# Two gated networks in four parts, with seven block products for most pairs of tiles

## What was changed

`SevenFFN` moves ahead of the first FFN and also takes the first two, each in four parts of eight pairs. The first six pairs of the first part stay plain, the other 26 pairs use the seven products. For these FFNs (`taps == 2`) the value branch is convolved as well, from a copy in SBUF (`m.v`), and the product of gate and value goes to SBUF (`act_raw`, in the place that its low part then takes) instead of back to its PSUM bank; VectorE subtracts the high part there. GpSimd takes the value weight's low half first, then the gate weight's. Down projections of eight blocks a tile have one weight unit a tile and are added up over four parts. The third and fourth FFN keep their two parts; for them names of places and a semaphore change.

```diff
+    *((f"f0_{_s}{_a}", 16 if _s == "up" else 8, 1024) for _a in range(4) for _s in ("up", "dn")),
...
+        gelu_places = Places(0, 8, BIG + 16 * KB, (BIG + 8 * KB, BIG + 24 * KB), BIG + 32 * KB, BIG + 48 * KB, BIG + 64 * KB,
+                             (BIG + 76 * KB, BIG + 80 * KB, BIG + 84 * KB),
+                             h_sums + [(M_, M_ + 4 * KB, M_ + 8 * KB, M_ + 12 * KB)])
...
-        ffn0 = FFN(0, (16, 16), "gelu", "ffn1_0", ffn_pre0)
...
+        ffn0 = SevenFFN(0, (8, 8, 8, 8), "gelu", "ffn1_0", ffn_pre0)
...
+            def apart(self, a, j):
+
+                return self.taps == 2 and self.seven(a, j)
...
+            def act_p7(self, act, a, j):
+                m_p7.wait(act, self.n(a, j) + 1)
+                if self.apart(a, j - 2):
+                    act.wait_ge(self.cv, self.v0 + 2 * (j + self.prev[a] - 1))
+                act.activation(self.m.v[:, j % 2, 256:512], self.gz(a, j)[0], ACT.Copy).then_inc(r_p7.sem, 1)
...
+                if self.taps == 2:
+                    act.wait_ge(self.u, 2 * i + 2)
+                    act.activation(self.up[a].bank(2 * j + 1)[:], self.value(a, j), ACT.Identity, bias=self.prm_col(c, 7),
+                                   scale=self.prm_col(c, 6)).then_inc(self.tap, 1)
...
+                def low_v():
+                    s_uv.wait(pool, n + 1)
+                    pool.wait_ge(hi_done, u + 2)
+                    pool.tensor_tensor(wlo[:, v, 512:1024], raw[:, v, 512:1024], whi[:, v, 512:1024].bitcast(F32),
+                                       ALU.subtract).then_inc(v_lo.sem, 1)
+
+                if self.taps == 2:
+                    low_v()
+                    low_g()
...
+                s_two.wait(dve, n + 1)
+                dve.tensor_tensor(self.m.sy[q][:, 512:1024], raw[:, g, 512:1024], self.m.sy[q][:, 0:512], ALU.subtract)                    .then_inc(s_four.sem, 1)
...
+            def conv(self, dve, a, j):
+                c = j + self.prev[a]
+                for v in range(self.taps):
+                    dst, src = self.up[a].bank(2 * j + v), self.value(a, j) if v else self.m.tg[:, j % 2, :]
...
+            def gated(self, dve, a, j):
+                up, b = self.up[a], self.up[a].bank(2 * j + 1)[:]
+                dve.wait_ge(self.u, 2 * self.index(a, j) + 2)
+                if self.taps == 2:
+                    dve.wait_ge(self.cv, self.v0 + 2 * (j + self.prev[a]) + 2)
+                up.freed(dve, 2 * j)
+                dve.tensor_tensor(self.m.act_raw[:, j, :] if self.apart(a, j) else b, self.m.tg[:, j % 2, :], b, ALU.mult)                    .then_inc(self.prod, 1)
+
+            def low(self, eng, a, j):
+                up = self.up[a]
+                eng.wait_ge(self.hi, self.index(a, j) + 1)
+                src = self.m.act_raw[:, j, :] if self.apart(a, j) else up.bank(2 * j + 1)[:]
+                eng.tensor_tensor(self.m.act_lo[:, j, :], src, self.m.act_hi[:, j, :].bitcast(F32),
+                                  ALU.subtract).then_inc(up.free(2 * j + 1), 1)
...
+                    for j in range(first, last + 1):
+                        if j < last:
+                            self.sums(dve, a, j + 1)
+                        if j >= 2 and j - 2 >= first - 1:
+                            self.gated(dve, a, j - 2)
+                        if j > first:
+                            self.c21(dve, a, j - 1)
+                        if j < last:
+                            self.low_v(dve, a, j + 1)
+                        if j >= 2 and j - 2 >= first - 1:
+                            self.low(dve, a, j - 2)
+                        if j > first:
+                            self.c11_c12_c22(dve, a, j - 1)
+                        if j < last:
+                            self.low_u(dve, a, j + 1)
+                        if j:
+                            self.conv(dve, a, j - 1)
```

More of the change, by code:

```diff
@@ L69 @@
           "uqr": ("uq", 4), "uqn": ("uq", 0)}
+QUARTER = {f"f{_f}_{_s}{_a}": (f"f{_f}_{_s}{_a // 2}", 16 * (_a % 2) if _s == "up" else _a % 2, 1 if _s == "up" else 2)
+           for _f in range(2) for _a in range(4) for _s in ("up", "dn")}
 FIRST = (0, 2, 5, 8)
@@ L76 @@
     ("ssd_dt", 1, 1024), ("ssd_xbc", 24, 1024), ("ssd_z", 16, 1024), ("ssd_out", 16, 1024),
-    ("f0_up0", 32, 1024), ("f0_dn0", 16, 1024), ("f0_up1", 32, 1024), ("f0_dn1", 16, 1024),
+    *((f"f0_{_s}{_a}", 16 if _s == "up" else 8, 1024) for _a in range(4) for _s in ("up", "dn")),
     *LRU_ORDER, ("lru_out", 16, 640),
-    ("f1_up0", 32, 1024), ("f1_dn0", 16, 1024), ("f1_up1", 32, 1024), ("f1_dn1", 16, 1024),
+    *((f"f1_{_s}{_a}", 16 if _s == "up" else 8, 1024) for _a in range(4) for _s in ("up", "dn")),
     ("ev_in", 20, 1024), ("glu", 2, 1024), ("ev_out", 8, 1024),
@@ L95 @@
     ("ssd_dt", 1, 1, 1), ("ssd_xbc", 24, 1, 1), ("ssd_z", 16, 1, 1), ("ssd_out", 8, 2, 1),
-    ("f0_up0", 32, 1, 1), ("f0_dn0", 8, 2, 1), ("f0_up1", 32, 1, 1), ("f0_dn1", 8, 2, 1),
+    *((f"f0_{_s}{_a}", 16 if _s == "up" else 8, 1, 1) for _a in range(4) for _s in ("up", "dn")),
     *((_n, 4, 1, 4) if _n[4] == "g" else (_n, _k, 1, 1) for _n, _k, _ in LRU_ORDER), ("lru_out", 8, 2, 1),
-    ("f1_up0", 32, 1, 1), ("f1_dn0", 8, 2, 1), ("f1_up1", 32, 1, 1), ("f1_dn1", 8, 2, 1),
+    *((f"f1_{_s}{_a}", 16 if _s == "up" else 8, 1, 1) for _a in range(4) for _s in ("up", "dn")),
     ("ev_in", 20, 1, 1), ("glu", 4, 1, 2), ("ev_out", 8, 1, 1),
@@ L103 @@
 ]
-WIDE = {"ev_in", "od_in", *(f"f{f}_up{a}" for f in range(4) for a in range(2))}
+WIDE = {"ev_in", "od_in", *(f"f{f}_up{a}" for f in range(4) for a in range(4))}
 PART0, UNIT_END, PLACE, USED = {}, [], {}, {}
@@ L205, in build_program @@
         tv = at("tv", BIG + 68 * KB, [P, 2, T])
[L207 to L226, removed]
+        class Places:
+            def __init__(self, f, tiles, act_lo, xs, t_hi, t_lo, b_hi, b_lo, sums):
+                self.act_hi = at(f"w{f}_act_hi", BIG, [P, tiles, T], F32R)
+                self.act_lo = at(f"w{f}_act_lo", act_lo, [P, tiles, T], F32R)
+                self.act_raw = at(f"w{f}_act_raw", act_lo, [P, tiles, T])
+                self.xs = [at(f"w{f}_xs{n}", o, [P, 4, T]) for n, o in enumerate(xs)]
+                self.t_hi = at(f"w{f}_t_hi", t_hi, [P, 4, 4, 256], F32R)
+                self.t_lo = at(f"w{f}_t_lo", t_lo, [P, 4, 4, 256], F32R)
+                self.t = at(f"w{f}_t", t_lo, [P, 4, 4, 256])
+                self.b_hi = at(f"w{f}_b_hi", b_hi, [P, 3, 4, 256], F32R)
+                self.b_lo = [at(f"w{f}_b_lo{n}", o, [P, 4, 256], F32R) for n, o in enumerate(b_lo)]
+                self.v = at(f"w{f}_v", place["nacc"], [P, 2, T])
+                self.tg = at(f"w{f}_tg", place["sqg"], [P, 2, T])
+                self.sx_lo = [at(f"w{f}_sx_lo{n}", o[0], [P, 1024], F32R) for n, o in enumerate(sums)]
+                self.sx_hi = [at(f"w{f}_sx_hi{n}", o[1], [P, 1024], F32R) for n, o in enumerate(sums)]
+                self.sy = [at(f"w{f}_sy{n}", o[2], [P, 1024]) for n, o in enumerate(sums)]
+                self.sy_lo = [at(f"w{f}_sy_lo{n}", o[2], [P, 1024], F32R) for n, o in enumerate(sums)]
+                self.sy_hi = [at(f"w{f}_sy_hi{n}", o[3], [P, 1024], F32R) for n, o in enumerate(sums)]
@@ new lines, in build_program @@
+        h_sums = [(H_ + o, H_ + o + 8 * KB, H_ + o + 16 * KB, H_ + o + 24 * KB) for o in (0, 4 * KB)]
+        silu_places = Places(2, 12, BIG + 24 * KB, (BIG + 8 * KB, BIG + 32 * KB), BIG + 48 * KB, BIG + 64 * KB, M_,
+                             (M_ + 12 * KB, BIG + 80 * KB, BIG + 84 * KB),
+                             h_sums + [(BIG + 16 * KB, BIG + 20 * KB, BIG + 40 * KB, BIG + 44 * KB)])
+        gelu_places = Places(0, 8, BIG + 16 * KB, (BIG + 8 * KB, BIG + 24 * KB), BIG + 32 * KB, BIG + 48 * KB, BIG + 64 * KB,
+                             (BIG + 76 * KB, BIG + 80 * KB, BIG + 84 * KB),
+                             h_sums + [(M_, M_ + 4 * KB, M_ + 8 * KB, M_ + 12 * KB)])
@@ L228, in build_program @@
+        plain_v = [at("plain_v0", place["nacc"], [P, T]), at("plain_v1", BIG + 14 * KB, [P, T])]
         zr = at("zr", place["zr"], [P, T])
@@ L487, in build_program @@
         KS = {"ssd_out": (8, 8), "lru_out": (5, 5), **{f"lru_g{g}": (1,) for g in range(5)}, "glu": (4,), "uqr": (3,), "uqn": (3,), "uk": (2,), "uv": (2,),
-              "f0_dn0": (8, 8), "f0_dn1": (8, 8), "f1_dn0": (8, 8), "f1_dn1": (8, 8),
               "f2_dn0": (6, 6), "f2_dn1": (5, 5), "f3_dn0": (6, 6), "f3_dn1": (5, 5)}
@@ L750, in __init__ @@
                 self.f, self.pairs, self.kind, self.prm, self.norm = f, pairs, kind, prm, pre_norm
-                self.up = [stage[f"f{f}_up{a}"] for a in range(2)]
-                self.dn = [stage[f"f{f}_dn{a}"] for a in range(2)]
+                self.up = [stage[f"f{f}_up{a}"] for a in range(len(pairs))]
+                self.dn = [stage[f"f{f}_dn{a}"] for a in range(len(pairs))]
                 self.u, self.tap, self.c1, self.cv, self.prod, self.hi = ffn_sems
@@ L755, in __init__ @@
```

(29 more changed lines are left out.)

915 lines of the change are left out of this document (456 added, 459 removed).

## The computation

```python
def conv_ffn(u, w_up, conv_w, conv_b, w_down):
    hcv = causal_dwconv(u @ w_up, conv_w, conv_b)
    g = hcv[..., :D_FF]
    v = hcv[..., D_FF:]
    return ((jax.nn.gelu(g.astype(jnp.float32)) * v.astype(jnp.float32)).astype(u.dtype) @ w_down).astype(u.dtype)
```

## Where the time went without the edit

| | us |
|---|---|
| median of 3 runs | 2872.73 |
| lowest, highest | 2872.41, 2875.05 |
| the profiled execution's own time | 2874.93 |
| its span in the trace | 2873.2 |
| TensorE (PE) busy | 2807.9 (98%) |
| VectorE (DVE) busy | 1470.5 (51%) |
| ScalarE (ACT) busy | 1341.9 (47%) |
| GpSimd (POOL) busy | 1466.5 (51%) |

### One profiled run, no edit

The page is one execution under the profiler, slowest core; times in us unless marked ns, Lnnn a source line. Parts: engine busy times, 40 slices in busy tenths (PEclk is TensorE's granted clock), DMA queues, the critical chain, the costliest instruction groups (busy, mean ns, idle before and its releaser), DMA issues.

```text
span 2873.2 us, 36612 instructions
## 1 busy us (share of the span) xinstructions
PE 2807.9 (98%) x14415; PEld 2362.7 (82%) x14415; DVE 1470.5 (51%) x2151; ACT 1341.9 (47%) x2009; POOL 1466.5 (51%) x812
## 2 busy tenths in 40 slices
PE   9999999999999999999999999799999999999998
PEld 7877778888888887888888878678989878789897
DVE  6767525522550593653155146746728556376372
ACT  6446535422442683643244244635536455455362
POOL 5435555444445577544444548426646642375553
PEclk9999999999999999999999999999999999999999
DMA  4211223333333233233333333022333322132332
GB/s 147 83 58 59 67 80 103 95 96 98 100 95 96 77 92 92 88 96 96 97 100 96 96 88 110 8 71 92 94 112 101 98 85 70 59 103 86 109 97 85
DMA packets 88906, 256.97 MB, mean 89 GB/s; under 512 B 17440, under 2 KB 22688, under 8 KB 88736
## 3 DMA queue, kind: packets, MB, share of 16 engines
q1 hardware_dynamic: 77600, 252.14, 28.9%
q10 hardware_dynamic: 11136, 2.49, 0.5%
HBM read 248.30 MB, written 2.10 MB: 87 GB/s over the span
## 4 chain that ended last, share of the span: by engine, by line
PE 86%; DVE 7%; ACT 3%; issue 2%; DMA 1%; POOL 0%; DVEq 0%; SPq 0%; ACTq 0%; POOLq 0%
PE bank L440 19%; PE bank L442 19%; PE bank L441 19%; PE bank L1851 3%; PE bank L1852 3%; PE bank L1853 3%; PE bank L472 1%; PE bank L477 1%; PE bank L473 1%; PE bank L996 1%; PE bank L997 1%; PE bank L998 1%; DVE bank L1370 1%; PE bank L1929 1%; PE bank L1930 1%
## 5 line engine op out<-in xcount | busy, mean ns | idle before, releaser
L3457 POOL TENSOR_TENSOR wlo<-raw,whi 128x1024 fp32r<-128x1024 f32 (+3 forms) x384 | 880.1, 2295 | 1067.0 <-ACT whi L385 1059.7
L385 ACT ACTIVATE whi<-raw 128x1024 fp32r<-128x1024 f32 (+3 forms) x494 | 482.2, 978 | 825.9 <-DMA raw<-in_f_dn 331.9
L440 PE MATMUL bank<-h_hi,whi 128*128 128x512 f32 x1696 | 665.1, 392 | 2.1 <-ACT xbc L1205 2.1
L442 PE MATMUL bank<-h_hi,wlo 128*128 128x512 f32 x1696 | 660.0, 389 | 0.0
L441 PE MATMUL bank<-h_lo,whi 128*128 128x512 f32 x1696 | 659.9, 389 | 0.0
L440 PEld LDWEIGHTS bank<-h_hi,whi 128*128 128x128 f32 x1696 | 318.3, 188 | 71.9 <-ACT xbc L1205 3.8
L441 PEld LDWEIGHTS bank<-h_lo,whi 128*128 128x128 f32 x1696 | 318.4, 188 | 67.6 <-issue 2.2
L442 PEld LDWEIGHTS bank<-h_hi,wlo 128*128 128x128 f32 x1696 | 318.3, 188 | 66.5
L440 PE MATMUL bank<-act_hi,whi 128*128 128x512 f32 x512 | 199.5, 390 | 0.0
L441 PE MATMUL bank<-act_lo,whi 128*128 128x512 f32 x512 | 199.2, 389 | 0.0
L442 PE MATMUL bank<-act_hi,wlo 128*128 128x512 f32 x512 | 199.2, 389 | 0.0
(11 more groups left out here) (596 smaller groups left out, 6110.6 us busy)
## 6 DMA issues: line engine op xcount, KB each, us to landing
raw<-in_f_up SPq DMA_DIRECT2D x216, 512.0 KB, 3.6
raw<-in_f_dn SPq DMA_DIRECT2D x64, 512.0 KB, 3.6
raw<-in_f_dn SPq DMA_DIRECT2D x32, 384.0 KB, 3.1
raw<-in_ssd_xbc SPq DMA_DIRECT2D x22, 512.0 KB, 3.6
raw<-in_lru_in SPq DMA_DIRECT2D x20, 512.0 KB, 3.6
raw<-in_ev_in SPq DMA_DIRECT2D x20, 512.0 KB, 3.4
raw<-in_f_dn SPq DMA_DIRECT2D x32, 320.0 KB, 2.9
raw<-in_ssd_z SPq DMA_DIRECT2D x16, 512.0 KB, 3.6
```

The source lines that it names most:

```text
L385: act.activation(whi[:, s, first:WIDTH[u]], raw[:, s, first:WIDTH[u]], ACT.Copy).then_inc(hi_done, 1)
L440: pe.matmul(out, wh, hi, start=kt == 0, stop=False)
L442: last = pe.matmul(out, wl, hi, start=False, stop=kt == n - 1)
L3457: pool.tensor_tensor(wlo[:, s, 0:n], raw[:, s, 0:n], whi[:, s, 0:n].bitcast(F32), ALU.subtract)\
```

## Expected

It took TensorE to bound the two gated networks before, VectorE after the change. From 2872.7 us it took 12 us for six parts and added 2 us given back: about 2863 us, between 2840 and 2884.

## On the chip

The kernel now needs 0.89% more time.

The kernel after took 2898.59 us (median of 3 runs, 2897.7 to 2902.32) against 2872.73 us before: 25.9 us slower, a ratio of 1.0089 (95% interval 1.0074 to 1.0103). The time lies above the range of the prediction, and on the other side of the kernel before.

A forecast was written before the change was run, and what follows sets the result against it.

The forecast's parts named there:

- Ceiling: First two gated networks, TensorE-bound: 26 pairs each move from plain to seven products, 0.80 us a pair, at most 41.6 us.
- VectorE takes over the bound: Seven-product pairs: two VectorE operations with two SBUF operands lose 1.0 to 1.5 us beside GpSimd, pace about 11.2 us.
- Gain of a part: Each of six parts of eight seven-product pairs ends 2 us sooner than in plain form, 12 us.
- What is given back: First pairs, with sums over tokens beside two convolutions, and additional borders between parts cost an estimated 2 us.
- the way to a slower kernel: Port waits at full length each pair and TensorE still before each down projection, 2 us at eight parts: 2883 us.

## Review

### Why the prediction was wrong

**Ceiling: right.** The prediction put it at 0.80 us a pair, 10.88 us in plain form against 10.08 us from seven products, for 52 pairs, 41.6 us. With the two holds of VectorE (below) taken away a pair took 10.10 us.

**VectorE takes over the bound: right.** It estimated 11.2 us a pair for VectorE, with 1.0 to 1.5 us of that lost where two operations with two SBUF operands meet GpSimd. Measured were 10.98 us, with 0.38 us (the weight sum, 1.07 against 0.69 us) and 0.47 us (the subtraction for the product's low part, 1.16 against 0.69 us). The estimate was a little too high because both operations ended 0.55 us after the GpSimd operation that they met, so they were held only for its rest. With GpSimd's old order put back (gate half first) the weight sum took 0.69 us and a pair 10.61 us (kernel 2879.07 us); with the product back in its PSUM bank the subtraction took 0.69 us and a pair 10.47 us (2872.96 us); with both 10.10 us (2857.47 us). The Trainium skill ("SBUF — State Buffer", section "Who interferes with whom") states that a VectorE instruction with two SBUF inputs contends with a GpSimd instruction that reads SBUF, and that one with at most one SBUF input, outside the 2-port modes, does not. The trace agrees: with the product in PSUM the same subtraction took 0.69 us while GpSimd was at the same work.

**Gain of a part: right in kind, too large.** It estimated that each of the six whole parts of eight seven-product pairs ends 2 us sooner, 12 us; they ended 1.5 us sooner each (85.5 against 87.0 us), 9 us.

**What is given back: this step failed.** It put the first pairs, with the sums over tokens, and the additional borders between parts at 2 us together. These cost some 27 us, and the ends of the networks, which it put at nothing, nearly 6 us more: some 33 us against a gain of 9 us. Of the 36 us between the forecast of 2863 us and the measured 2898.59 us, 31 us are this term and 3 us the gain; the last 2 us are not placed.

- First parts (six plain pairs, then two from seven products): 7.0 us each, 14 us. The prediction knew that a weight sum had taken 2.04 us beside GpSimd's long stretch, but priced the holds for the steady pace alone. In the first two networks both branches are convolved in the plain pairs, and the sums over tokens took up to 3.10 us each beside GpSimd; VectorE was busy 19.72 of 20 us and TensorE waited 4.29 us for it ahead of the first seven-product pair. Behind that wait TensorE's granted clock was 0.50, the lower of its two levels (1.2 of 2.4 GHz), for some 6 us, which cost about 2.3 us (25 matmuls started 0.21 us apart instead of 0.12 us), and the two seven-product pairs took 23.9 instead of 20.2 us. With the sums over tokens left out (constants in their places) the wait and the low clock went, and the kernel took 2888.59 us, 10.0 us less; but the two pairs still took 23.5 us, with 1.8 us of waiting for GpSimd and 1.0 us of standing still in place of the low clock. How much of VectorE's delay is the second convolution and how much the holds of the sums was not measured.
- Borders: 1.7 us in each of eight down projections, 13 us. The prediction named this wait as the way to a slower kernel, at 2 us a part, and gave it only a share of the 2 us in its sum. The last subtraction of a part took 2.55 instead of 0.69 us because GpSimd was then splitting the next weights. With the product in PSUM the wait was gone, with as many parts.
- End of each network: 2.8 us in the first for GpSimd's last addition for the statistics, which the prediction did not see. In the trace that addition stands behind GpSimd's split of a weight of the next mixer (2.37 us); no run took it away, so the cause is not shown.

**Main cause.** The subtraction for the product's low part, with both operands in SBUF, and the weight sum, which meets GpSimd since the order of its halves was turned, hold VectorE in every steady pair, and the subtraction also at every border. With both undone and all else kept the kernel took 2857.47 us instead of 2898.59 us, and was faster than the kernel before (2873.89 us on that chip). So 41.1 us, more than the whole loss of 25.9 us, lie in these two choices: about 25 us in the six whole parts (81.3 to 81.6 instead of 85.5 us each) and 13 us at the borders. Of the first parts' cost 6.2 of the 7.0 us each remain in that faster kernel, with the wait of 4.3 us, and so does the cost of the ends.

### What to carry to other kernels

When a change loads an engine up to the pace of the bounding one, count its operations once more for every place where the schedule is not steady: the first pair, the last pair of a part, the preparation. In this kernel an operation of VectorE with two SBUF operands that met GpSimd ended 0.55 us after GpSimd's operation (1.07, 1.16 and 2.55 us in place of 0.69 us), so beside a busy GpSimd one of its operands was better left in PSUM. Such a hold shows in the trace as a longer duration, not as an idle time, so compare an operation's least and greatest durations before reading its waits.

### What was not expected of the hardware

The same subtraction took 0.69 us with one operand in PSUM, and 1.16 or 2.55 us with both in SBUF, by how much was left of GpSimd's operation. GpSimd was held too: its split of the sums took 2.87 us beside the held subtraction and 2.41 us with the product in PSUM.

A wait of 4.29 us cost TensorE more than itself: behind it matmuls of 256 columns started 0.21 us apart instead of 0.12 us for some 6 us, at a granted clock of 0.50 (0.83 over the 20 us around it). In this stretch of 2 us the granted clock is the third number from the end:

```profile
494.00:496.00 2.00, 1.44 (x7) 1.15 (x6) 1.93 (x3) 0.60 (x1) 2.00 (x1) 0.50 0.00 0
```

With the sums over tokens left out, TensorE's longest wait there was 1.82 us and the granted clock 1.00.
